# Sink maxima and softmax denominator sums of a hybrid decoder layer as one-source reductions on VectorE

## The chip, the cores and the metric

The kernel runs on the 8 cores of one Trainium2 chip, one launch, and each core does one eighth of the query tokens. The metric is the device time of the slowest core in microseconds (us).

## The reference, cut to what matters

One layer (Griffin-style): an adaptive RMSNorm, one input projection, two attention branches of 8 heads each, gates, an output projection, and a final RMSNorm. All arithmetic is float32. The two places that the change touches are the softmax maximum of the sliding-window branch (with a learned sink per head) and the softmax denominators of both branches:

```python
# sliding window, 8 query heads, window 128
sink = sinks.astype(jnp.float32).reshape(SWA_KV_HEADS, SWA_GROUP)[None, None, :, :, None, None]
m = jnp.maximum(jnp.max(logits, axis=-1, keepdims=True), sink)
p = jnp.exp(logits - m)
denom = jnp.sum(p, axis=-1, keepdims=True) + jnp.exp(sink - m)
out = jnp.einsum('bnkgqs,bnskd->bnqkgd', (p / denom).astype(v.dtype), v_band)
# forgetting attention, 8 heads, causal over 2048 keys
logits = logits + cqb[..., None] - ck
p = jax.nn.softmax(logits, axis=-1)
```

## The kernel before

**Precision.** Every float32 product on TensorE is made of three products of rounded halves (hi and lo). So each weight unit, each block of probabilities and each projection is split: ScalarE (ACT in the rows) copies the rounded hi half, and VectorE (DVE) or GpSimd (POOL) subtracts it to get the lo half. For a weight unit, DVE makes the lo half of one column half and POOL of the other (L669, a helper: `lo = raw - hi`, both inputs in SBUF).

**Stages.** Each core has two blocks of 128 query tokens. The first stage (to about 216 us) makes keys and values of all tokens. Then come the projections of the own tokens (8 tiles, each 8 "pieces" of TensorE work), the 8 sliding heads (about 278 to 334 us), the 8 forgetting heads (to about 425 us), and the merge, the output projection and the norm (to the end).

**Order.** The function `second_stage` writes one list of steps by hand, and each engine's program goes through that list and does its part of each step, so the order on every engine is fixed, and semaphores hold them together. Between the sliding heads stand the last 32 pieces, the gate tiles' projection, as work for TensorE (PE): four of them for each head, matmuls at L1028, L1029 and L1030. For sliding head `i` the list has, in short:

```python
order.extend([("turn_p", i, 0), ("inverse", i)])
order.extend([("score", i + 1, 0)] if nxt else [("score", NH, c) for c in range(2)])
...
order.append(("exp", i + 1, 0))
```

with pieces of the projection, `split` steps (L669) and the value product between them.

- `score`: PE makes the logits in PSUM. DVE takes the maximum of each of the two blocks (L2019, a reduction over PSUM), and then (L2020) the maximum with the sink and the negation, into `neg_m`.
- `exp`: ACT waits for `neg_m`, and makes the probabilities `p` with their row sums in `den` (L1647), and the sink's term (L1650).
- `turn_p`: PE transposes the probabilities (L1344), ACT copies the hi half (L1670), DVE subtracts for the lo half (L2033, one input in PSUM).
- `inverse`: DVE adds up the denominator (L2043 for sliding heads, L2046 for forgetting heads), and takes the reciprocal (L2049); POOL scales the head's gate row by it (L980).
- `tile_out`: ACT copies a finished tile from PSUM (L1617) before PE may write to its banks again.
- `copy_k`: POOL copies half of the next but one forgetting head's keys (L960, two halves of 1024 columns back to back).

The lines on DVE that the change replaces are these:

```python
step_(nc.vector.reduce_max(part_max[:, r, 0:2], bank.rearrange("p (b k) -> p b k", b=2), AX.X))
nc.vector.tensor_scalar(neg_m[:, r, :], part_max[:, r, 0:2], sink[:, h:h + 1], -1.0, ALU.max, ALU.mult).then_inc(m_ready, 1)
step_(nc.vector.tensor_tensor(d3[:, 6:8], d3[:, 0:2], d3[:, 2:4], ALU.add))
step_(nc.vector.tensor_tensor(d3[:, 7:8], d3[:, 1:2], d3[:, 2:3], ALU.add))
```

`step_` makes the instruction raise a semaphore that DVE itself then waits for, so that the next one reads what this one wrote. In forgetting heads 9 and 10 (`U_OA` units) the list has a `split` right behind `inverse`, so DVE's L669 stands there behind L2046 and L2049. Heads are numbered 0 to 7 (sliding) and 8 to 15 (forgetting).

Of the kernel before, what the change touches and what calls it, by code (L numbers as in the profile page):

```python
# [20 lines left out]
ALU = mybir.AluOpType  # L21
ACT = mybir.ActivationFunctionType
AX = mybir.AxisListType
# [6 lines left out]
P = 128  # L30
# [4 lines left out]
NH = 8  # L35
# [65 lines left out]
def chain(eng, sem):  # L101

    count = [0]

    def step(instruction):
        count[0] += 1
        instruction.then_inc(sem, 1)
        eng.wait_ge(sem, count[0])
    return step
# [163 lines left out]
def build(nc, I, out):  # L273
# [48 lines left out]
    def sem(name):  # L322
        return stack.enter_context(nc.semaphore(name))

    with ExitStack() as stack:
        def sb(name, shape, dt=F32, on=stack):
            return on.enter_context(nc.sbuf_tensor(name, shape, dt))
# [7 lines left out]
        win_mask = sb("win_mask", [P, 4 * P], BF16)  # L335
        no_pred = sb("no_pred", [P, 1])
        sink = sb("sink", [P, NH])
        bf_row = sb("bf_row", [P, NH])
        ada_bias = sb("ada_bias", [P, KT])
        ada = sb("ada", [P, 3 * KT])  # L340
# [71 lines left out]
        with ExitStack() as second:  # L412
# [7 lines left out]
            p = sb("p", [P, 2, 6 * CH], F32, second)  # L420
            z = sb("z", [P, 2, 2 * W], F32, second)
            part_max = sb("part_max", [P, 2, 6], F32, second)
            neg_m = sb("neg_m", [P, 2, 2], F32, second)
# [20 lines left out]
        consts = sem("consts")  # L444
# [80 lines left out]
        m_ready = sem("neg_max_ready")  # L525
# [35 lines left out]
        RESIDUAL_PARTS = [slice(0, D)], [slice(0, CH), slice(CH, D)]  # L561
        K_TILES = W // P
        K_PAIRS = K_TILES // 2
        ONES, EARLY_CONSTS, CONSTS = 3, 13, 14
        SMALL = 6 * 16

        def tile_halves(n):
# [149 lines left out]
        with nc.Block() as block:  # L717
# [180 lines left out]
            def _(gp):  # L898
                made = [0]

                def const(instruction):
                    made[0] += 1
                    instruction.then_inc(consts, 1)
                    gp.wait_ge(consts, made[0])
# [35 lines left out]
                gp.wait_ge(small, SMALL)  # L940

                const(gp.tensor_scalar(win_mask[:, 0:P], win_mask[:, 0:P], no_pred[:, 0:1], 0.0, ALU.add, ALU.add))
                assert made[0] == CONSTS, made[0]
                for u in range(U_TILE, U_TILE + WD):
                    lo_unit(gp, nc.gpsimd, unit_lo, u, 1)
                for step, *what in order:
# [6 lines left out]
                    elif step == "copy_k":  # L953
                        h = what[0]
# [16 lines left out]
                    elif step == "inverse":  # L971
                        i = what[0]
                        kind, h = HEADS[i]
# [9 lines left out]
                    elif step == "head_out":  # L983
                        i = what[0]
                        kind, h = HEADS[i]
# [22 lines left out]
                    elif step == "rope_pair":  # L1008

                        b, twice = what  # L1010
# [701 lines left out]
            def _(dv):  # L1712
                step_ = chain(dv, dve)
# [217 lines left out]
                for step, *what in order:  # L1931
# [31 lines left out]
                    elif step == "rope_q":  # L1963
                        b = what[0]
# [46 lines left out]
                    elif step == "score":  # L2011
                        i, c = what
                        kind, h = HEADS[i]
                        r = i % 2
                        no = score_no[key]
                        bank = ps[:, score_bank[no], :]
                        dv.wait_ge(s_done, no + 1)
                        if kind == SWA:
                            step_(nc.vector.reduce_max(part_max[:, r, 0:2], bank.rearrange("p (b k) -> p b k", b=2), AX.X))  # L2019
                            nc.vector.tensor_scalar(neg_m[:, r, :], part_max[:, r, 0:2], sink[:, h:h + 1], -1.0, ALU.max, ALU.mult).then_inc(m_ready, 1)  # L2020
                        else:
                            bank = ps[:, score_bank[no]:score_bank[no] + 2, :].rearrange("p b c -> p (b c)")
                            if c == 0:
                                nc.vector.reduce_max(neg_m[:, r, 0:1], bank, AX.X, negate=True).then_inc(m_ready, 1)  # L2024
                            else:
                                last = nc.vector.reduce_max(part_max[:, r, c - 1:c], bank, AX.X)
                                if c == 2:
                                    step_(last)
                                    nc.vector.reduce_max(neg_m[:, r, 1:2], part_max[:, r, 0:2], AX.X, negate=True).then_inc(m_ready, 1)
# [5 lines left out]
                    elif step == "inverse":  # L2035
                        i = what[0]
                        kind, h = HEADS[i]
                        r = i % 2

                        d3 = den[:, i % 3, :]  # L2040
                        if kind == SWA:
                            dv.wait_ge(den_ready, i + 1)
                            step_(nc.vector.tensor_tensor(d3[:, 6:8], d3[:, 0:2], d3[:, 2:4], ALU.add))  # L2043
                        else:
                            dv.wait_ge(s_free, score_no["score", i, 2] + 1)
                            step_(nc.vector.tensor_tensor(d3[:, 7:8], d3[:, 1:2], d3[:, 2:3], ALU.add))  # L2046
                        if i >= 2:
                            dv.wait_ge(z_ready, i - 1)
                        nc.vector.reciprocal(rec[:, r, :], d3[:, 6:8]).then_inc(rec_ready, 1)  # L2049
# [2 lines left out]
                    elif step == "head_out":  # L2052
                        i = what[0]
                        kind, h = HEADS[i]
# [42 lines left out]
                    elif step == "residual":  # L2097

                        b, n = what
# [7 lines left out]
                    elif step == "roots":  # L2107
                        b = what[0]
# [10 lines left out]
                    elif step == "normalize":  # L2119
                        b = what[0]  # L2120
# [72 lines left out]
```

## Time and profile before

| what | value |
|---|---|
| device time, median of 3 runs | 472.19 us (471.7 to 472.4) |
| profiled execution, its own time | 471.97 us |
| its span on the slowest core (core 7) | 470.3 us |
| spans of the 8 cores | 468.4 to 470.3 us |
| busy share of the span: PE, DVE, ACT, POOL | 93%, 69%, 54%, 35% |

The device time of the profiled execution is 1.67 us more than the span from the first to the last instruction of its slowest core. PE's busy share is high, and its matmuls overlap each other in the records, so a stall of PE shows best as a distance between the starts of two neighbouring matmuls.

### The profile page before, as it was taken

Reading aid. Unit: us, or ns where it says so; the run is one execution under the profiler, and the core shown is the slowest. Engines: PE = TensorE matmul, PEld = TensorE weight load, DVE = VectorE, ACT = ScalarE, POOL = GpSimd, SP = SyncE. Lnnn points to the kernel's source line nnn. Section 1 sums busy time; section 2 is a strip of 40 time slices with the busy share of each in tenths; the row PEclk is TensorE's granted clock in tenths of the full one; section 3 lists DMA queues with packets and bytes.
Section 4 is the critical chain, followed back from the end, with each engine's and each line's share of the span. In section 5 each row is a group of like instructions: output and inputs, shape, how many; then the busy total and the mean of one; then the engine's idle time right before and its main releaser. Section 6 shows DMA issues by size and latency. Waiting matters only on the chain.

```text
span 470.3 us, 7867 instructions; the slowest of 8 cores (468.4 to 470.3 us)
## 1 busy us (share of the span) xinstructions
PE 439.1 (93%) x2834; PEld 386.1 (82%) x2834; DVE 325.4 (69%) x606; ACT 253.4 (54%) x467; POOL 165.6 (35%) x189
## 2 busy tenths in 40 slices
PE   3499999999999999999999999999989899999992
PEld 0398999999999999999877788877767677777882
DVE  1998558576767676635498555767679999736956
ACT  4577654251414142422664667766578878874522
POOL 3354630000000000020365835658455666356450
PEclk9999999999999999999999999999999999999998
DMA  7999584687957475423755444877974567928802
GB/s 214 316 326 348 156 267 96 175 239 183 286 135 233 118 237 157 108 71 78 220 183 171 153 139 137 243 217 253 289 258 180 187 213 256 330 81 275 275 1 89
DMA packets 48175, 92.77 MB, mean 197 GB/s; under 512 B 5301, under 2 KB 32373, under 8 KB 44918
## 3 DMA queue, kind: packets, MB, share of 16 engines
q1 hardware_dynamic: 48138, 92.27, 63.4%
q8 instruction: 23, 0.38, 0.3%
q14 instruction: 14, 0.11, 0.1%
HBM read 72.19 MB, written 20.07 MB: 196 GB/s over the span
## 4 chain that ended last, share of the span: by engine, by line
PE 59%; DVE 12%; DMA 10%; ACT 8%; issue 6%; POOL 3%; SPq 2%; DVEq 0%; ACTq 0%; POOLq 0%
PE ps L1028 11%; PE ps L1029 11%; PE ps L1030 11%; PE ps L1066 5%; PE ps L1067 5%; PE ps L1068 5%; DMA ada_b<-in_ada_t 4%; DMA ada_a<-in_ada_t 4%; PE ps L1344 2%; PE ps L1365 2%; ACT wd_hi L1436 2%; PE ps L1326 2%; DVE h_own L2033 1%; PE ps L1327 1%; DMA v_parts<-v_st 1%
## 5 line engine op out<-in xcount | busy, mean ns | idle before, releaser
L669 POOL TENSOR_TENSOR wd_lo<-raw,wd_hi 128x512 fp32r<-128x512 f32 (+1 forms) x39 | 56.0, 1437 | 202.0 <-ACT wd_hi L1436 183.0
L1028 PE MATMUL ps<-wd_hi,h_own 128*128 128x512 f32 (+1 forms) x144 | 56.4, 392 | 1.9 <-DVE wd_lo L669 1.4
L1030 PE MATMUL ps<-wd_hi,h_own 128*128 128x512 f32 (+1 forms) x144 | 54.9, 381 | 0.0
L1029 PE MATMUL ps<-wd_lo,h_own 128*128 128x512 f32 (+1 forms) x144 | 54.7, 380 | 0.0
L1436 ACT ACTIVATE wd_hi<-raw 128x512 fp32r<-128x512 f32 x64 | 38.6, 627 | 18.9 <-PE ps L1030 16.7
L669 DVE TENSOR_TENSOR wd_lo<-raw,wd_hi 128x512 fp32r<-128x512 f32 (+1 forms) x38 | 31.8, 838 | 24.2 <-ACT wd_hi L1436 16.1
L1490 ACT ACTIVATE k_hi<-ps 128x512 fp32r<-128x512 f32 x16 | 9.3, 600 | 56.7 <-PE ps L1068 56.7
L1344 PEld LDWEIGHTS ps<-ident,p 128*128 128x128 f32 x224 | 26.6, 140 | 12.1 <-issue 3.5
L1028 PE MATMUL ps<-wv_hi,h_odd 128*128 128x264 f32 (+1 forms) x128 | 36.3, 284 | 0.0
L1029 PE MATMUL ps<-wv_lo,h_odd 128*128 128x264 f32 (+1 forms) x128 | 36.2, 283 | 0.0
L1030 PE MATMUL ps<-wv_hi,h_odd 128*128 128x264 f32 (+1 forms) x128 | 36.1, 282 | 0.0
L1344 PE MATMUL ps<-ident,p 128*128 128x128 f32 x224 | 34.1, 275 | 1.8 <-DVE az L2066 0.8
L2033 DVE TENSOR_TENSOR h_own<-ps,h_own 128x512 fp32r<-128x512 f32 x48 | 31.7, 682 | 5.0 <-ACT h_own L1670 4.7
L1796 DVE TENSOR_TENSOR k_lo<-ps,k_hi 128x512 fp32r<-128x512 f32 x16 | 10.9, 692 | 34.6 <-ACT k_hi L1490 34.6
L1028 PEld LDWEIGHTS ps<-wd_hi,h_own 128*128 128x128 f32 x144 | 27.1, 188 | 7.2 <-DVE wd_lo L669 1.4
L1670 ACT ACTIVATE h_own<-ps 128x512 fp32r<-128x512 f32 x48 | 27.2, 596 | 8.2 <-PE ps L1344 8.2
L1030 PEld LDWEIGHTS ps<-wd_hi,h_own 128*128 128x128 f32 x144 | 27.0, 188 | 5.5
L1660 ACT ACTIVATE p<-ps,neg_m 128x1024 f32<-128x1024 f32 x24 | 26.9, 1119 | 8.0 <-DVE neg_m L2024 5.6
L1029 PEld LDWEIGHTS ps<-wd_lo,h_own 128*128 128x128 f32 x144 | 27.2, 189 | 4.2
L1066 PE MATMUL ps<-h_even,wk_hi 128*128 128x256 f32 x96 | 27.4, 285 | 0.0
L1028 PE MATMUL ps<-wv_hi,h_even 128*128 128x256 f32 (+1 forms) x96 | 27.4, 285 | 0.0
L1066 PE MATMUL ps<-h_odd,wk_hi 128*128 128x256 f32 x96 | 27.3, 284 | 0.0
(311 smaller groups left out, 1365.2 us busy)
## 6 DMA issues: line engine op xcount, KB each, us to landing
raw<-in_w_units SPq DMA_DIRECT2D x52, 512.0 KB, 4.9
v_parts<-v_st SPq DMA_DIRECT2D x16, 512.0 KB, 4.1
kA<-k_parts SPq DMA_DIRECT2D x8, 1024.0 KB
v<-v_parts SPq DMA_DIRECT2D x8, 1024.0 KB, 6.9
xt<-in_x_t SPq DMA_DIRECT2D x7, 1024.0 KB, 8.4
ada_b<-in_ada_t SPq DMA_DIRECT2D x8, 512.0 KB, 17.4
k_parts<-k_hi SPq DMA_DIRECT2D x64, 64.0 KB, 2.5
k_parts<-k_lo SPq DMA_DIRECT2D x64, 64.0 KB, 2.3
```

Source lines behind the costliest of these rows:

```text
L669: engine.tensor_tensor(lo[:, cols], raw_of(u)[:, cols], f32(hi[:, cols]), ALU.subtract).then_inc(done, 1)
L1028: nc.tensor.matmul(o, hi, w_hi, start=begin, stop=False)
L1029: nc.tensor.matmul(o, hi, w_lo, start=False, stop=False)
L1030: return nc.tensor.matmul(o, lo, w_hi, start=False, stop=end)
L1066: nc.tensor.matmul(o, wk_hi[:, k, cols], h[:, k, 0:PT_], start=begin, stop=False)
L1067: nc.tensor.matmul(o, wk_hi[:, k, cols], h[:, k, PT_:2 * PT_], start=False, stop=False)
L1068: return nc.tensor.matmul(o, wk_lo[:, k, cols], h[:, k, 0:PT_], start=False, stop=end)
L1344: last = nc.tensor.transpose(ps[:, turn_bank[key], s * P:(s + 1) * P], p[:, i % 2, a:a + P], ident[:])
L1436: nc.scalar.activation(wd_of(0, u)[:, cols], raw_of(u)[:, cols], ACT.Copy).then_inc(tile_hi, 1)
L1660: nc.scalar.activation(p[:, r, c * D:(c + 1) * D], ps[:, bank:bank + 2, :].rearrange("p b c -> p (b c)"), ACT.Exp, bias=neg_m[:, r, blk:bl ...
L1670: nc.scalar.activation(pt_of(n)[:, :, 0, :], ps[:, turn_bank[key], :].rearrange("p (s t) -> p s t", s=4), ACT.Copy).then_inc(turn_act, 1)
L2033: nc.vector.tensor_tensor(pt_of(n)[:, :, 1, :], ps[:, turn_bank[key], :].rearrange("p (s t) -> p s t", s=4), f32(pt_of(n)[:, :, 0, :]), AL ...
```

## The change

Three small instructions of DVE get another form, and a small table of constants is made for one of them.

- A table `swa_max` holds for each sliding head and each of the two blocks a pair: the block's maximum, and a copy of the head's sink. POOL writes the sink copies once, in the first stage, behind the mask of the window (two copies of 8 columns), and the constants' count that others wait for goes from 14 to 16.
- The maximum of each block (L2019 before) is written into the table, and `neg_m` (L2020 before, a tensor_scalar with the sink as a column of scalars) is now a negated reduce_max over the pair.
- The two sums of denominators (L2043 and L2046 before, tensor_tensor) are now tensor_reduce over the same numbers where they stand in `den`.
- DVE also waits for the constants ahead of each sliding head's maximum.

```diff
+        swa_max = sb("sliding_max_beside_sink", [P, NH, 2, 2])
...
-        ONES, EARLY_CONSTS, CONSTS = 3, 13, 14
+        ONES, EARLY_CONSTS, CONSTS = 3, 13, 16
...
                 const(gp.tensor_scalar(win_mask[:, 0:P], win_mask[:, 0:P], no_pred[:, 0:1], 0.0, ALU.add, ALU.add))
+                for b in range(2):
+                    const(gp.tensor_copy(swa_max[:, :, b, 1], sink[:]))
...
                         if kind == SWA:
-                            step_(nc.vector.reduce_max(part_max[:, r, 0:2], bank.rearrange("p (b k) -> p b k", b=2), AX.X))
-                            nc.vector.tensor_scalar(neg_m[:, r, :], part_max[:, r, 0:2], sink[:, h:h + 1], -1.0, ALU.max, ALU.mult).then_inc(m_ready, 1)
+                            dv.wait_ge(consts, CONSTS)
+                            step_(nc.vector.reduce_max(swa_max[:, h, :, 0], bank.rearrange("p (b k) -> p b k", b=2), AX.X))
+                            nc.vector.reduce_max(neg_m[:, r, :], swa_max[:, h], AX.X, negate=True).then_inc(m_ready, 1)
...
                             dv.wait_ge(den_ready, i + 1)
-                            step_(nc.vector.tensor_tensor(d3[:, 6:8], d3[:, 0:2], d3[:, 2:4], ALU.add))
+                            step_(nc.vector.tensor_reduce(d3[:, 6:8], d3[:, 0:4].rearrange("p (x b) -> p b x", b=2), AX.X, ALU.add))
...
                             dv.wait_ge(s_free, score_no["score", i, 2] + 1)
-                            step_(nc.vector.tensor_tensor(d3[:, 7:8], d3[:, 1:2], d3[:, 2:3], ALU.add))
+                            step_(nc.vector.tensor_reduce(d3[:, 7:8], d3[:, 1:3], AX.X, ALU.add))
```

No instruction of PE, ACT, DVE or the DMA queues changes its place. On DVE, the last denominator and maximum of the sliding stage (head 6's `inverse` and head 7's `score`) stood in these rows before; each row is a line, an operation, what it writes and reads, and the semaphores that it waits for:

```order
L2043 TENSOR_TENSOR den<-den 128x2 [waits denominators_ready]
L2049 RECIPROCAL rec<-den 128x2 [waits z_scaled,dve_steps]
L2019 TENSOR_REDUCE part_max<-ps 128x2 [waits scores_done]
L2020 TENSOR_SCALAR neg_m<-part_max,sink 128x2 [waits dve_steps]
L669 TENSOR_TENSOR wd_lo<-raw,wd_hi 128x512 [waits tile_unit_half_hi]
L2066 TENSOR_TENSOR az<-att,ps 128x256 [waits gated_lo_ready,head_ready,turned]
```

The same place of the changed kernel, whose lines are one to four higher:

```order
L2047 TENSOR_REDUCE den<-den 128x2 [waits denominators_ready]
L2053 RECIPROCAL rec<-den 128x2 [waits z_scaled,dve_steps]
L2023 TENSOR_REDUCE sliding_max_beside_sink<-ps 128x2 [waits consts,scores_done]
L2024 TENSOR_REDUCE neg_m<-sliding_max_beside_sink 128x2 [waits dve_steps]
L670 TENSOR_TENSOR wd_lo<-raw,wd_hi 128x512 [waits tile_unit_half_hi]
L2070 TENSOR_TENSOR az<-att,ps 128x256 [waits gated_lo_ready,head_ready,turned]
```

Nothing moved; the sum and the maximum became reductions, and the reduction over PSUM waits for one semaphore more.

## Rows read from the trace of the kernel before

**Rows 1.** Stages: stretch, length, busy us of PE, PEld, DVE, ACT, POOL; clock, DMA

```profile
280.00:330.00 50.00, 49.00 (x253) 39.76 (x253) 33.76 (x64) 35.64 (x85) 32.29 (x40) 1.00 0.67 202
340.00:410.00 70.00, 66.58 (x405) 51.85 (x404) 61.75 (x93) 56.16 (x101) 38.10 (x57) 1.00 0.68 237
```

**Rows 2.** Duration lines (ns, min/median/max) of the small DVE operations, by source line

```profile
L2020 DVE TENSOR_SCALAR neg_m<-part_max,sink x8: 228/494/782, 281.0 to 328.4; 128x2 f32<-128x2 f32 x8
L2043 DVE TENSOR_TENSOR den<-den x8: 321/356/1000, 284.9 to 333.6; 128x2 f32<-128x2 f32 x8
L2046 DVE TENSOR_TENSOR den<-den x8: 148/222/890, 350.0 to 414.9; 128x1 f32<-128x1 f32 x8
L2029 DVE TENSOR_REDUCE neg_m<-part_max x8: 154/155/156, 339.5 to 404.7; 128x1 f32<-128x2 f32 x8
```

**Rows 3.** Timeline (start us, duration us), DVE and POOL: a sum that waits

```profile
303.81 0.98 DVE L2043 TENSOR_TENSOR den<-den 128x2 f32<-128x2 f32 x1
...
303.48 1.29 POOL L669 TENSOR_TENSOR wd_lo<-raw,wd_hi 128x512 fp32r<-128x512 f32 x1
```

**Rows 4.** Timeline, DVE and POOL: a reduction beside a POOL operation

```profile
377.68 0.15 DVE L2029 TENSOR_REDUCE neg_m<-part_max 128x1 f32<-128x2 f32 x1
...
377.38 0.73 POOL L1002 TENSOR_TENSOR att<-g_st,moved 64x256 f32<-64x256 f32 x1
```

**Rows 5.** Timeline, DVE and POOL: a DVE operation between two of POOL

```profile
331.23 1.05 DVE L669 TENSOR_TENSOR wd_lo<-raw,wd_hi 128x512 fp32r<-128x512 f32 x1
...
330.99 0.74 POOL L1020 TENSOR_TENSOR az_lo<-az,az_hi 128x256 fp32r<-128x256 f32 x1
331.81 1.06 POOL L1005 TENSOR_TENSOR att<-moved 64x256 f32<-64x256 f32 x1
```

**Rows 6.** Waits in 280 to 330 us (total us, times, longest)

```profile
ACT p L1647 <- DVE neg_m L2020: 9.9, 7, 2.1
```

**Rows 7.** Timeline of PE in the sliding stage

```profile
287.46 0.63 PE L1344 MATMUL ps<-ident,p 128*128 128x128 f32 x4 [0.21 <-ACT p L1647]
...
306.61 0.39 PE L1028 MATMUL ps<-wd_hi,h_own 128*128 128x512 f32 x1
...
307.78 0.40 PE L1030 MATMUL ps<-wd_hi,h_own 128*128 128x512 f32 x1
308.37 0.63 PE L1344 MATMUL ps<-ident,p 128*128 128x128 f32 x4 [0.19 <-ACT p L1647]
...
323.09 0.40 PE L1030 MATMUL ps<-wd_hi,h_own 128*128 128x512 f32 x1
323.42 0.63 PE L1344 MATMUL ps<-ident,p 128*128 128x128 f32 x4
...
324.45 0.28 PE L1310 MATMUL ps<-wkB,qA_swa 128*128 128x256 f32 x1
325.17 0.50 PE L1028 MATMUL ps<-wd_hi,h_own 128*128 128x512 f32 x1 [0.44 <-ACT g_st L1617]
```

**Rows 8.** Timeline of DVE, POOL and PE around forgetting head 9

```profile
358.52 0.89 DVE L2046 TENSOR_TENSOR den<-den 128x1 f32<-128x1 f32 x1
359.44 0.17 DVE L2049 RECIPROCAL rec<-den 128x2 f32<-128x2 f32 x1
359.52 1.40 DVE L669 TENSOR_TENSOR wd_lo<-raw,wd_hi 128x512 fp32r<-128x512 f32 x1
...
362.64 1.21 DVE L2024 TENSOR_REDUCE neg_m<-ps 128x1 f32<-128x1024 f32 x1
...
358.36 2.02 POOL L960 CAST kB<-kA 64x1024 fp32r<-64x1024 f32 x2
...
365.14 0.50 PE L1326 MATMUL ps<-kA,qA_fox 128*128 128x512 f32 x1 [0.57 <-ACT p L1660]
```

**Rows 9.** Timeline: DVE behind the sum of head 11, and POOL's idle time

```profile
379.60 1.89 DVE L2033 TENSOR_TENSOR h_own<-ps,h_own 128x512 fp32r<-128x512 f32 x3 [0.17 <-ACT h_own L1670]
...
203.61 1.32 POOL L669 TENSOR_TENSOR wd_lo<-raw,wd_hi 128x512 fp32r<-128x512 f32 x1 [132.97 <-ACT wd_hi L1436]
```

## The prediction

> **What bounds the kernel now.** I read the page first (PE 93% busy), then the busy time by stage. In the sliding heads' stage PE is busy 49.00 of 50 us and DVE only 33.76; in the forgetting heads' stage PE has 66.58 and DVE 61.75 of 70 [rows 1]. So in the first stage a shorter DVE operation counts only where PE stalls behind it, and in the second DVE itself is nearly full.
>
> Next, the durations of the operations that change. L2020, two numbers per partition, takes 228 to 782 ns, the sum L2043 321 to 1000, and the sum L2046 148 to 890 [rows 2]. Work of that size should not spread so. The timeline says why: the sum at 303.81 us takes 0.98 us and ends at 304.79, just behind the POOL subtraction that ran from 303.48 to 304.77 [rows 3]. The engine waits inside its instruction, while POOL works; no semaphore shows it. A reduction, L2029, lasts 154 to 156 ns all eight times [rows 2], also at 377.68 us, in the middle of a POOL operation (377.38 to 378.11) [rows 4]. So the wait belongs to the form of the instruction, and the forms that the change puts in are those of L2029.
>
> Then, who waits for DVE. In the sliding stage ACT waits 9.9 us in seven waits for `neg_m` [rows 6], and PE's own stalls come from ACT: 0.21 us at 287.46 behind the probabilities; at 308.37, 0.59 us after the start before it, where the same pair at 323.09 and 323.42 takes 0.33, so 0.26 lost; and at 325.17, 0.72 us after a matmul whose like starts follow in 0.12, so 0.60 lost behind ACT's tile copy, which stands behind the probabilities in ACT's order [rows 7]. Two more, at 300.84 and 316.15, are like the second and smaller (0.14 each by the same measure). That is 1.35 us in all.
>
> **The change, part by part.**
>
> *The maxima (8 of L2020).* The new form reads four numbers instead of L2029's two and writes two instead of one. I take 0.16 us, L2029's 155 ns and a little. Bounds: 0.15 from below; from above L2020's own median of 0.49, if the reduction waited for POOL too. Saved: (0.49 - 0.16) x 8 = 2.6 us of DVE.
>
> *The sums (8 of L2043, 8 of L2046).* Again 0.16. At the median a sum of the sliding heads saves 0.2 us and one of the forgetting heads 0.06, and the longest save 0.84 and 0.73 [rows 2]; so it matters which ones are long, and what stands behind them.
>
> Here a rule speaks against the change. The Trainium skill (VectorE: DVE Perf Modes, Rules for kernel authors) calls tensor_reduce the slowest operation of VectorE, and advises against it on a hot path. By that page alone I would add time here. The row decides otherwise at this size: L2029's 155 ns stands beside 148 for the quickest L2046, a tensor_tensor [rows 2].
>
> *What that gives in the sliding stage.* Each head's exp can start earlier by what the sum and the maximum ahead of it lose. At 303.81 that is 0.82 and then, at the maximum behind it, up to 0.6. All five stalls of PE have ACT's wait for `neg_m` ahead of them and are shorter than what is given back, except the 0.21, which is about level. PE is the chain there, so what it doesn't stall comes off the end: 1.35 us. Bounds: 0 if ACT's earlier start is used up by its other waits (it waits for PE's pieces too), and 2 if small delays that I have not counted go as well.
>
> *What stays.* DVE's own L669 has two inputs in SBUF and waits for POOL as before. Where it stands behind L2020 the wait passes to it, and it ends when it did; only `neg_m` is earlier. That costs nothing, as nobody stalls for that half.
>
> *Forgetting heads.* Of the long L2046 waits, three stand where DVE next waits for ACT anyway: after the sum of head 11 DVE still sits idle 0.17 us before 379.60, until ACT's copy [rows 9]. They give nothing. Head 9 is different. There L2046 starts at 358.52, waits for the first half of POOL's key copy (358.36, two halves in 2.02 us), and ends at 359.41; L669 comes at 359.52, finds the second half, and ends at 360.92 [rows 8]. Without the first wait, the sum and the reciprocal (0.17) are over by 358.9 and L669 is already there when the first half ends, at about 359.38. Who goes first then? The rows have such a case: L669 on DVE asked at 331.23, during a POOL operation that ended at 331.73; it ended at 332.28, and the next POOL operation, from 331.81, took 1.06 instead of 0.73 [rows 4, 5]. The one that waits goes between. So L669 ends near 359.38 + 0.55 = 359.93 instead of 360.92: 0.99 us. DVE is the chain from there to L2024 at 362.64, and PE stalls 0.57 us behind it at 365.14 [rows 8], with two smaller stalls before; ACT and PE have other work at that point, so I take 0.95. Bounds: 0.7 (only the wait itself) and 1.0. In head 10 the sum falls between POOL's operations already and nothing is saved.
>
> *The last sliding head's sum* (0.63 us) stands ahead of the first forgetting maximum; PE works off its pieces there without a stall, so 0, or 0.47 if that cover is thinner than it looks.
>
> *The table and the wait.* POOL's two copies of 8 columns stand behind the mask in the first stage, where POOL then sits idle 133 us until 203.61 [rows 9]. Even 1 us each is hidden. DVE's wait for the constants was met some 200 us earlier; it adds at most 0.03 us to each of 8 heads, what lies between neighbouring instructions.
>
> **The sum.** 1.35 + 0.95 = 2.3 us. From the profiled execution's own 471.97 us (span 470.3) that makes 469.7. The median of the runs before is 0.22 above that execution, well inside the range.
>
> **The rivals.**
>
> *Half of it.* Only one of the two stages gives its time back. In the sliding stage ACT has waits of 0.4 to 0.7 us for PE's pieces, which may take what `neg_m` gives; or in head 9 POOL goes first and only 0.1 remains. Time: 470.6 (sliding alone) to 471.0 (head 9 alone).
>
> *More of it.* The stalls go, head 7's 0.47 counts, and the small delays with them: 2.3 + 0.47 + 0.3 = 3.1, so 468.9.
>
> *It does nothing.* The four-number reductions wait for POOL as the old forms do, for no row has a reduction of this very shape. Against that stand L2029's eight equal durations. Time: 472.0. The Trainium skill (SBUF — State Buffer, Who interferes with whom) says that on this chip tensor_reduce never contends with GpSimd; by that page this rival falls.
>
> *Slower.* DVE's L669, no longer held up by its neighbours, comes earlier and goes ahead of POOL. POOL is then late by 0.55 us each time, and with it its halves of the weights. Before, POOL's half of one unit is ready at 304.77 [rows 3] and PE first reads it at 306.61 [rows 7], 1.84 us later. It takes four such losses in a row without POOL catching up, and 1 us for each unit beyond: 473.0. POOL waits for ACT before most of its subtractions, which speaks against it.
>
> **How the numbers follow.** The forecast (both stages, 469.2 to 470.4) has 0.55; half of it 0.17; more of it 0.06; nothing 0.15; slower 0.07. A measurement here tells about 0.2% (0.9 us) from no change, so all of the first three are faster: 0.78. Same is 0.15, slower 0.07. The range goes from 468.6, below the case of more, to 471.6, which takes in half of it and the nearer part of nothing.
>
> **What the profile after would show.** L2024 (the new maximum), L2047 and L2050 (the new sums) each at 0.15 to 0.18 us in all 24, whatever POOL does. ACT's wait for `neg_m` down from 9.9 to near 5 us. PE's stall behind `g_st` (0.44 us in its row) gone, and those behind the probabilities. In head 9, L670 right behind a short sum, over 0.9 us or so after it starts, and POOL's second key copy later by half a us. The forecast is wrong if the new forms spread as the old did, if the sliding stage from 280 us to the first forgetting maximum is not more than 1 us shorter, or if head 9 keeps its length.

## The result, and the profile after

| | device time, median | n |
|---|---|---|
| before | 472.92 us | 20 |
| changed | 471.31 us | 20 |

The ratio of changed to before is 0.9958, with a 95% interval of 0.9944 to 0.9971: 2.0 us faster, 1.4 to 2.6 by the interval. The forecast was 2.3. The medians of the table, over all 20 executions each, lie 1.6 us apart. In some executions the cores of one die (four of the eight) or of both show a lower granted clock and take longer; the ratio leaves these out (2 of 20 before, 1 of 20 changed), and seven of the kernels below (max_only, sums_only, fox_sum_only, one_column, max_only_2, sums_only_2, four_pool_copies), which had no others, get no device time and are compared by stage, on the less disturbed die, whose granted clock was 0.99 to 1.00 in the stages compared.

The page of the changed kernel is that of its slowest core, core 0:

```profile
span 470.7 us, 7873 instructions; the slowest of 8 cores (466.0 to 470.7 us)
PE 439.5 (93%) x2830; PEld 388.0 (82%) x2834; DVE 320.3 (68%) x606; ACT 253.3 (54%) x467; POOL 165.2 (35%) x191
```

The shares say nothing new, and the span is no shorter than before's 470.3 us. The cores' spans say more:

```profile
core 0: 470.7 us, clock 0.993
core 1: 466.5 us, clock 0.996
...
core 7: 466.1 us, clock 0.994
```

Seven of the eight are at 466 to 468 us, where before had 468.4 to 470.3. Core 0 lost its time long before the changed code. Its timeline of PE, and its waits from 225 to 285 us (total, times, longest):

```profile
248.65 0.80 PE L1031 MATMUL ps<-wd_hi,h_own 128*128 128x512 f32 x1 [2.90 <-DVE wd_lo L670]
```

```profile
ACT wd_hi L1439 <- DMA raw<-in_w_units: 2.9, 1, 2.9
```

One weight unit's transfer came late, and ACT, DVE and PE stood behind it. Behind these 2.90 us without a matmul core 0's granted clock was 0.50 from 249 to 251.5 us (the lower level, 1.2 GHz), and its matmuls start 0.43 us apart there where they start 0.23 apart at 1.00. Core 1 has 0.16 us at that place. So I read the rest from core 7, as the rows before were, and measure stages by distances between starts that no early delay can touch. The marks are DVE's reductions over PSUM. Timeline of DVE before, core 7 (first sliding maximum, second and third forgetting maxima):

```profile
280.26 0.69 DVE L2019 TENSOR_REDUCE part_max<-ps 128x2 f32<-128x512 f32 x1
...
343.83 1.22 DVE L2024 TENSOR_REDUCE neg_m<-ps 128x1 f32<-128x1024 f32 x1
...
352.71 1.23 DVE L2024 TENSOR_REDUCE neg_m<-ps 128x1 f32<-128x1024 f32 x1
```

and of the changed kernel, core 7, with the fourth (before's stands at 362.64 in [rows 8]):

```profile
279.06 0.69 DVE L2023 TENSOR_REDUCE sliding_max_beside_sink<-ps 128x2 f32<-128x512 f32 x1
...
340.28 1.23 DVE L2028 TENSOR_REDUCE neg_m<-ps 128x1 f32<-128x1024 f32 x1
...
349.15 1.23 DVE L2028 TENSOR_REDUCE neg_m<-ps 128x1 f32<-128x1024 f32 x1
...
358.39 1.21 DVE L2028 TENSOR_REDUCE neg_m<-ps 128x1 f32<-128x1024 f32 x1
```

From the first to the second mark (the sliding stage, below) before takes 343.83 - 280.26 = 63.57 us, the changed kernel 61.22. Head 9, from the third to the fourth, takes 9.93 and 9.24. Medians over the eight cores, worked out in the same way:

| us | before | changed | difference |
|---|---|---|---|
| sliding stage | 63.59 | 61.22 | -2.37 |
| head 8 | 8.88 | 8.88 | 0 |
| head 9 | 9.93 | 9.24 | -0.69 |
| head 10 | 9.92 | 9.90 | -0.02 |
| heads 8 to 15, second to last maximum | 55.72 | 55.04 | -0.68 |
| last maximum to the end | 70.67 | 70.72 | +0.05 |

Apart from one core each (0 after, 2 before), the cores agree within 0.02 us in the sliding stage of the changed kernel and within 0.06 in that of before. So a core is 3.0 us shorter where the change works. The device time, which is that of the slowest core, got 2.0 of that. What lies ahead of the first mark varies by core and run with the transfers: 278.4 to 280.3 us before, 278.9 to 283.5 after.

The operations themselves. Duration lines (ns, min/median/max) of the changed kernel, core 7; they answer to [rows 2]:

```profile
L2024 DVE TENSOR_REDUCE neg_m<-sliding_max_beside_sink x8: 157/157/158, 279.8 to 325.0; 128x2 f32<-128x4 f32 x8
L2047 DVE TENSOR_REDUCE den<-den x8: 145/147/147, 283.5 to 330.3; 128x2 f32<-128x4 f32 x8
L2050 DVE TENSOR_REDUCE den<-den x8: 144/145/147, 346.5 to 410.7; 128x1 f32<-128x2 f32 x8
```

All 24 are flat to 3 ns, where the old ones reached 782, 1000 and 890. ACT's waits for the maximum, 278 to 328 us, answer to [rows 6]:

```profile
ACT p L1650 <- DVE neg_m L2024: 3.9, 4, 1.8
```

And busy time by stretch, against [rows 1]:

```profile
280.00:330.00 50.00, 50.00 (x265) 41.86 (x264) 32.15 (x64) 36.86 (x87) 34.66 (x44) 1.00 0.73 224
340.00:410.00 70.00, 66.89 (x409) 52.62 (x407) 60.22 (x94) 57.49 (x102) 36.16 (x55) 1.00 0.65 227
```

PE, 49.00 of 50 us before, has no idle time left in the first stretch, with 12 more matmuls in it.

Head 9 in the changed kernel, DVE, POOL and ACT of core 7, against [rows 8]:

```profile
354.96 0.14 DVE L2050 TENSOR_REDUCE den<-den 128x1 f32<-128x2 f32 x1
355.14 0.17 DVE L2053 RECIPROCAL rec<-den 128x2 f32<-128x2 f32 x1
355.23 1.45 DVE L670 TENSOR_TENSOR wd_lo<-raw,wd_hi 128x512 fp32r<-128x512 f32 x1
...
355.09 2.48 POOL L963 CAST kB<-kA 64x1024 fp32r<-64x1024 f32 x2
...
351.99 0.60 ACT L1682 ACTIVATE g_st<-ps 128x512 f32<-128x512 f32 x1
...
353.03 0.73 POOL L996 TENSOR_TENSOR g_st<-g_st 128x256 f32<-128x256 f32 x1 [4.74 <-ACT g_st L1682]
```

The sum is short, L670 follows, waits for POOL's first half and runs before the second: POOL's pair takes 2.48 us for 2.02. But counted from the third mark POOL's casts begin at 5.94 us, where before had 358.36 - 352.71 = 5.65. The cause stands two rows on: POOL's L996 starts 0.44 us after ACT's copy ends at 352.59. In head 10 the same pair has 0.14:

```profile
361.22 0.60 ACT L1682 ACTIVATE g_st<-ps 128x512 f32<-128x512 f32 x1
...
361.96 0.73 POOL L996 TENSOR_TENSOR g_st<-g_st 128x256 f32<-128x256 f32 x1 [2.42 <-ACT g_st L1682]
```

### The profile page after: what moved, and what is told of

Its sections match the earlier page's. It is cut to its first block, busy times and chain, and to the rows that moved or that the text cites. A ratio compares the mean times of both kernels' runs of the same rounds, so it can differ in the third digit from the quotient of the medians.

```text
span 470.7 us, 7873 instructions; the slowest of 8 cores (466.0 to 470.7 us)
## 1 busy us (share of the span) xinstructions
PE 439.5 (93%) x2830; PEld 388.0 (82%) x2834; DVE 320.3 (68%) x606; ACT 253.3 (54%) x467; POOL 165.2 (35%) x191
## 4 chain that ended last, share of the span: by engine, by line
PE 67%; DVE 8%; DMA 7%; SPq 5%; issue 4%; POOL 4%; ACT 4%; DVEq 0%; POOLq 0%; ACTq 0%
PE ps L1031 13%; PE ps L1032 13%; PE ps L1033 13%; PE ps L1069 5%; PE ps L1070 5%; PE ps L1071 5%; DMA ada_b<-in_ada_t 4%; SPq L761 3%; PE ps L1347 3%; PE ps L1368 2%; PE ps L1329 1%; DVE h_own L2037 1%; SPq L727 1%; DMA v_parts<-v_st 1%; DVE neg_m L2028 1%
## 5 line engine op out<-in xcount | busy, mean ns | idle before, releaser
L670 POOL TENSOR_TENSOR wd_lo<-raw,wd_hi 128x512 fp32r<-128x512 f32 (+1 forms) x39 | 55.4, 1422 | 206.2 <-ACT wd_hi L1439 187.5
L670 DVE TENSOR_TENSOR wd_lo<-raw,wd_hi 128x512 fp32r<-128x512 f32 (+1 forms) x38 | 33.6, 886 | 30.1 <-ACT wd_hi L1439 21.9
```

The lines of the kernel that those rows point to most:

```text
L670: engine.tensor_tensor(lo[:, cols], raw_of(u)[:, cols], f32(hi[:, cols]), ALU.subtract).then_inc(done, 1)
```

## The experiments

Three questions stood after the result: is it the form of the instruction that waits, or the work; why did the sliding stage give 2.37 us and not 1.35; why did head 9 give 0.69 and not 0.95.

### One part alone

max_only is the changed kernel with the two sums as they were:

```diff
-step_(nc.vector.tensor_reduce(d3[:, 6:8], d3[:, 0:4].rearrange("p (x b) -> p b x", b=2), AX.X, ALU.add))
+step_(nc.vector.tensor_tensor(d3[:, 6:8], d3[:, 0:2], d3[:, 2:4], ALU.add))
...
-step_(nc.vector.tensor_reduce(d3[:, 7:8], d3[:, 1:3], AX.X, ALU.add))
+step_(nc.vector.tensor_tensor(d3[:, 7:8], d3[:, 1:2], d3[:, 2:3], ALU.add))
```

> The changed kernel with both sums put back as tensor_tensor; only the sliding maximum runs over the table. The stretch from the first sliding maximum to the second forgetting maximum took 63.59 us before and 61.22 after (median of 8 cores). Theory A (the old forms wait for GpSimd, and PE gets back its stalls behind ACT, each no more than it is long): the maximum alone moves exp by 0.33, 0.07, 0.07, 0.61, 0.61, 0.62, 0.34 us in heads 0 to 6, so the stretch is 1.4 to 1.6 us shorter, near 62.1, and head 9 keeps 9.93 us; the old sums still spread from 0.32 to 1.0 us. Rival B (the gain goes by the number of instructions taken from the wait): a third of it, 0.8 us, 62.8. Device time 0.3% less by A.

sums_only is the kernel before with both sums as reductions (the `+` and `-` above exchanged), without the table; fox_sum_only has only the second, of the forgetting heads.

> The kernel before with both sums as tensor_reduce, the maximum as before. Theory A: the sums alone move exp by 0.17 to 0.2 us in four heads and by 0.8 in heads 4 and 6, so the stretch from the first sliding to the second forgetting maximum is 1.7 to 2.0 us shorter, near 61.8; with max_only that is more than the whole 2.37, as both pay for the same stalls. Head 9 goes from 9.93 to 9.24 us or less. Rival B (parts add up): 2.37 less what max_only gave. Device time 0.5% less by A.

> The kernel before with only the forgetting heads' sum as tensor_reduce. Asked: why head 9 gave 0.69 us and not 0.95. In the profile after, the start of POOL's addition behind ACT's copy of head 8 is 0.44 us after that copy's end where all others are 0.14, and so POOL's key copy and DVE's subtraction behind it are 0.3 us late. Theory C: that is a matter of where POOL's program stands (two more instructions than before), so without them head 9 takes 8.95 us here. Rival D: the 0.3 comes from the shorter sum itself, and head 9 takes 9.24. By both the sliding stretch stays at 63.59.

Measured, in us, on cores 0 to 3 (medians; before and changed on all eight cores of their own profiles):

| | sliding stage | head 9 |
|---|---|---|
| before | 63.59 | 9.93 |
| max_only | 61.64 (-1.95) | 9.26 |
| sums_only | 61.50 (-2.09) | 8.98 |
| fox_sum_only | 63.60 (0) | 8.96 |
| changed | 61.22 (-2.37) | 9.24 |

Both parts gave more than was expected of them (1.4 to 1.6 and 1.7 to 2.0 us), by 0.35 and 0.1 us that no run explains. The two parts overlap: 1.95 and 2.09, but 2.37 together. Whichever of two neighbouring waits goes, most of the exp's delay goes with it, since PE needs only a few tenths at each place. The form that stays still waits. Duration lines of max_only and of sums_only, core 0:

```profile
L2047 DVE TENSOR_TENSOR den<-den x8: 322/360/1257, 296.3 to 343.3; 128x2 f32<-128x2 f32 x8
```

```profile
L2020 DVE TENSOR_SCALAR neg_m<-part_max,sink x8: 228/308/1041, 292.1 to 337.6; 128x2 f32<-128x2 f32 x8
```

Their longest, 1257 and 1041 ns, are above before's, as the remaining one now comes earlier into POOL's operation. ACT's waits for the maximum (max_only 290 to 345 us, and sums_only):

```profile
ACT p L1650 <- DVE neg_m L2024: 6.4, 6, 2.0
```

```profile
ACT p L1647 <- DVE neg_m L2020: 6.6, 7, 1.9
```

6.4 and 6.6 lie between before's 9.9 and the 3.9 of both together.

Head 9 went against the expectation. max_only has the old sum there, so 9.93 was expected, and it still gives 0.67. Its DVE, POOL and ACT, core 0:

```profile
368.19 0.15 DVE L2050 TENSOR_TENSOR den<-den 128x1 f32<-128x1 f32 x1
...
368.46 1.47 DVE L670 TENSOR_TENSOR wd_lo<-raw,wd_hi 128x512 fp32r<-128x512 f32 x1
...
365.22 0.60 ACT L1682 ACTIVATE g_st<-ps 128x512 f32<-128x512 f32 x1
...
366.28 0.74 POOL L996 TENSOR_TENSOR g_st<-g_st 128x256 f32<-128x256 f32 x1 [5.07 <-ACT g_st L1682]
...
368.35 2.48 POOL L963 CAST kB<-kA 64x1024 fp32r<-64x1024 f32 x2
```

POOL starts its L996 0.46 us after ACT's end, so the casts begin at 368.35, after the old sum is over in 0.15. So the sum meets nobody. In fox_sum_only, core 0, POOL is on time (0.14 us after 368.68), the casts start before the sum, and the new form alone gives 0.97:

```profile
368.08 0.60 ACT L1679 ACTIVATE g_st<-ps 128x512 f32<-128x512 f32 x1
...
368.82 0.74 POOL L993 TENSOR_TENSOR g_st<-g_st 128x256 f32<-128x256 f32 x1 [4.76 <-ACT g_st L1679]
...
370.89 2.50 POOL L960 CAST kB<-kA 64x1024 fp32r<-64x1024 f32 x2
...
371.04 0.14 DVE L2046 TENSOR_REDUCE den<-den 128x1 f32<-128x2 f32 x1
...
371.30 1.20 DVE L669 TENSOR_TENSOR wd_lo<-raw,wd_hi 128x512 fp32r<-128x512 f32 x1
```

So two kernels without the table (sums_only, fox_sum_only) are on time, and two with it (changed, max_only) are late. max_only_2 and sums_only_2 are max_only and sums_only once more on another chip. They gave no device time, which was what they were expected to give, but they show whether chip or kernel sets head 9.

> The same kernel as max_only, for its device time at full clock. In max_only the sliding stretch was 61.64 us and head 9 took 9.26 on the four cores of the less disturbed die; if those hold here, a core is 1.95 + 0.67 = 2.6 us shorter than before, some 0.55% of the device time.

> The same kernel as sums_only, for its device time at full clock. With its sliding stretch of 61.5 us and head 9 of 8.98 a core is 2.1 + 0.95 = 3.05 us shorter than before, some 0.65% of the device time.

They gave 61.63 and 61.49 for the sliding stage and 9.26 and 8.94 to 8.99 for head 9 (cores 4 to 7): the kernel sets it.

### Is it the form? One column at a time

one_column keeps before's tensor_scalar and gives it one number per partition, twice:

```diff
-nc.vector.tensor_scalar(neg_m[:, r, :], part_max[:, r, 0:2], sink[:, h:h + 1], -1.0, ALU.max, ALU.mult).then_inc(m_ready, 1)
+for bb in range(2):
+    last = nc.vector.tensor_scalar(neg_m[:, r, bb:bb + 1], part_max[:, r, bb:bb + 1], sink[:, h:h + 1], -1.0, ALU.max, ALU.mult)
+last.then_inc(m_ready, 1)
```

> The kernel before with L2020 written as two tensor_scalar instructions of one column each, with the same sink as a scalar column; sums as before. It asks what in L2020's form makes it wait. Theory E (a mode that is open to operations on an even number of elements from one SBUF source): one element has no such mode, so both take 0.15 us whatever POOL does, and the sliding stretch is some 1.2 us shorter than 63.59. Rival F (the scalar column counts as a second SBUF source): the first of each pair waits as L2020 did (up to 0.78 us), and the stretch is as before or up to 1 us longer.

Duration line and one row of the timeline, core 0:

```profile
L2021 DVE TENSOR_SCALAR neg_m<-part_max,sink x16: 204/210/217, 293.8 to 340.1; 128x1 f32<-128x1 f32 x16
```

```profile
370.16 0.90 DVE L2048 TENSOR_TENSOR den<-den 128x1 f32<-128x1 f32 x1
```

Same operation, same sink operand, and none of 16 waits; the old sum in the same kernel still does. One was expected to take 0.15 us and takes 0.21. Two of them cost 0.42 us, 0.26 more than one reduction, and the sliding stage is 62.4 us: 1.2 gained, as expected, where max_only gains 1.95; head 9 stays at 9.93. So tensor_scalar does not wait as such: two numbers wait, one does not. The Trainium skill (VectorE: DVE Perf Modes, Mode 2×_2P) says that a one-source operation from SBUF is split in halves over both read ports when its outermost dimension longer than one is even, or odd and equal for source and destination. It also says (SBUF — State Buffer, Who interferes with whom) that GpSimd and such an operation take turns, each holding the shared ports for a whole instruction. The traces agree as far as they show it: 228 to 782 ns for two numbers beside POOL, 204 to 217 for one. The ports themselves are in no row, and no run here has three numbers or more.

pool_free keeps before's forms and takes POOL's work away instead: DVE makes the whole lo halves of the 30 late units.

```diff
-    vector_both = (U_OB + 1, U_OB + 2)
+    vector_both = (*range(U_TILE + WD, U_OA), U_OB + 1, U_OB + 2)
```

> The kernel before with the old forms throughout; DVE makes the whole lo half (1024 columns) of the 30 tile units from the third on, and POOL none of them. It asks whether POOL's work is what the old forms wait for. Theory A: L2020 near 0.16 to 0.23 us and L2043 near 0.16 in the heads where POOL has nothing else to do then, medians under 0.25 us (0.49 and 0.36 before); the longest waits are gone. Rival: the spread comes from DVE's own stream or from DMA, and it stays at 0.23 to 0.78 and 0.32 to 1.0. The sliding stretch itself may become longer by DVE's extra 0.5 us in each unit.

Duration lines, core 0:

```profile
L2020 DVE TENSOR_SCALAR neg_m<-part_max,sink x8: 228/228/228, 280.1 to 328.8; 128x2 f32<-128x2 f32 x8
L2043 DVE TENSOR_TENSOR den<-den x8: 143/150/391, 284.4 to 334.3; 128x2 f32<-128x2 f32 x8
```

With POOL out of the way the old maximum is flat too, 228 ns in all eight, and the old sum takes 143 to 151 ns in six of eight; two still take 385 and 391, and these are the ones that meet an operation POOL still has (the sum at 290.21 us ends at 290.60, and POOL's L1005 runs from 289.84 to 290.58). The 228 and the 150 are their own price: the reduction saves 0.07 us on the maximum and nothing on the sum, and the rest of the old median and the long cases went with POOL's work. The stage is 64.68 us, 1.1 longer than before, because DVE then does POOL's halves, and the one time was 473.93 us.

### Why head 9 gave less: the table's copies

table_by_dve takes the sink copies from POOL's program and gives them to DVE's, in the first stage; DVE's wait for the constants goes with them.

```diff
-                for b in range(2):
-                    const(gp.tensor_copy(swa_max[:, :, b, 1], sink[:]))
...
+                    for b in range(2):
+                        step_(nc.vector.tensor_copy(swa_max[:, :, b, 1], sink[:]))
...
-                            dv.wait_ge(consts, CONSTS)
```

> All three new forms, but the sink copies are written by VectorE (two copies in the first stage, where it makes the angles), so POOL's program and the count of constants are as in the kernel before, and DVE's extra wait is gone. In max_only head 9 went to 9.26 us with the old form of its sum, and in sums_only and fox_sum_only to 8.98; in the first POOL's addition behind ACT's copy began 0.46 us after that copy's end, in the others 0.15. Theory C (POOL's two more instructions put a 0.3 us hold there): here it starts after 0.15 us, head 9 takes 8.98, the sliding stretch 61.22 as after, and the kernel is 0.26 us shorter than after, 3.3 us on a core against before. Rival D (the hold comes with the table or the shorter stage): 9.24 again.

one_pool_copy writes the table with a single broadcast copy on POOL, four_pool_copies writes each of the two twice (`for b in (0, 1, 0, 1)`).

> The changed kernel with the sink copies written by one POOL instruction (a broadcast over the two blocks) where it has two. By theory C the hold in head 9 hangs on where an instruction stands in POOL's program: with one more than before it may be there (9.24) or not (8.98), or lie behind another instruction; with rival D it is 9.24. The sliding stretch is 61.22 either way.

> The changed kernel with each of POOL's two sink copies made twice, four instructions where one_pool_copy has one. With none or one more instruction than before POOL's addition in head 9 began 0.15 us after ACT's copy, with two 0.44. Theory C (a place in POOL's program): with four the hold has moved to another instruction or is there still, and head 9 is 8.98 or 9.24, with nothing between. If head 9 grew with the number of copies (9.5 and more), their number and not their place would be the cause.

| | copies on POOL | sliding stage | head 9 | device time |
|---|---|---|---|---|
| changed | 2 | 61.22 | 9.24 | 471.31 |
| table_by_dve | 0 | 61.19 | 8.99 | 470.14 (n = 8; ratio to before 0.9958, 0.994 to 0.9976) |
| one_pool_copy | 1 | 61.21 | 8.99 | 469.82, one run |
| four_pool_copies | 4 | 61.22 | 8.99 | none |

The 0.25 us of head 9 are read from the stages alone. The device times of the column come from different chips, and against before on its own chip table_by_dve has the same ratio as the changed kernel, 0.9958; so no run shows that device time gained from moving the copies.

ACT's copy and POOL's L996 in head 9, in table_by_dve, core 0 (0.15 us apart), and in four_pool_copies, core 5 (0.15 too):

```profile
351.92 0.60 ACT L1680 ACTIVATE g_st<-ps 128x512 f32<-128x512 f32 x1
...
352.67 0.73 POOL L994 TENSOR_TENSOR g_st<-g_st 128x256 f32<-128x256 f32 x1 [4.74 <-ACT g_st L1680]
```

```profile
354.18 0.60 ACT L1682 ACTIVATE g_st<-ps 128x512 f32<-128x512 f32 x1
...
354.93 0.73 POOL L996 TENSOR_TENSOR g_st<-g_st 128x256 f32<-128x256 f32 x1 [3.85 <-ACT g_st L1682]
```

That POOL's delay grows with the copies falls: with none, one and four it is on time, with two it is late (0.44 to 0.46 us), and that on all cores of each kernel. What is left is the place of this instruction in POOL's program, which every added instruction shifts by one.

pool_free, which has no table and 58 fewer instructions of POOL than before, bears that out. There the same operation is on time in head 9 and late in head 14, by 0.45 us, on all eight cores. ACT and POOL of core 0:

```profile
402.57 0.60 ACT L1679 ACTIVATE g_st<-ps 128x512 f32<-128x512 f32 x1
...
403.62 0.73 POOL L993 TENSOR_TENSOR g_st<-g_st 128x256 f32<-128x256 f32 x1 [4.51 <-ACT g_st L1679]
```

Counted through POOL's instructions in the traces, its waits on semaphores with them, the late one is the 193rd in each of the four kernels that have one (changed, max_only and its repetition, pool_free). In no other kernel is this operation the 193rd (head 9's is the 191st with no copy, the 192nd with one, the 195th with four), and in none is it late. So the place counts, and not the table. Why that place costs 0.3 us no run here shows; it stays open.

### A version that beats both

If DVE's L670 has to wait for POOL's key copy anyway, POOL may as well make that half too. table_by_dve_early_by_pool builds on table_by_dve and gives POOL the whole lo halves of the units that are rounded in heads 9 and 10:

```diff
-    vector_lo = [u for u in split_units if u >= U_TILE]
+    vector_lo = [u for u in split_units if u >= U_TILE and u not in ROUNDED_EARLY]
...
-                        lo_unit(gp, nc.gpsimd, unit_lo, what[0], 1)
+                        lo_unit(gp, nc.gpsimd, unit_lo, what[0], None if what[0] in ROUNDED_EARLY else 1)
```

> As table_by_dve, and the lo halves of the two weight units that are split in heads 9 and 10 are made by POOL alone, as one subtraction of 1024 columns each, so that DVE's subtraction of 512 columns, which waits for POOL's key copy, is gone from these heads. Theory G (DVE's subtraction and its wait lengthen these heads; POOL has 3 us of idle time in each): head 9 goes from 8.98 to 8.9 and head 10 from 9.90 to 8.9 to 9.1 us, 1.0 us or so less than table_by_dve, 4.2 us on a core against before. Rival H: POOL, with 2.5 us more to do, is late with the next head's addition, and the heads stay at 9.5 or above.

Device time 468.63 us (n = 6), ratio to before 0.9931 (0.9915 to 0.9947): 3.3 us faster, and 1.5 us below table_by_dve on the same chip. By the stages a core is 4.1 us shorter than before, 0.75 shorter than in table_by_dve. Head 9 takes 8.88 us, as head 8 and as expected; head 10 takes 9.27, from 9.91, where 8.9 to 9.1 was expected. Timeline (POOL, then DVE) and waits, core 0:

```profile
367.65 2.40 POOL L670 TENSOR_TENSOR wd_lo<-raw,wd_hi 128x1024 fp32r<-128x1024 f32 x1
...
363.66 0.42 DVE L2071 TENSOR_TENSOR az<-att,ps 128x256 f32<-128x256 f32 x1 [0.38 <-POOL att L1003]
```

```profile
PE ps L1345 <- DVE az L2071: 0.8, 3, 0.3
```

What is left in head 10 is no longer DVE's L670: DVE waits for POOL's `att`, and PE for what DVE makes of it. Head 12, which has no such unit, has the same 9.28. That this wait is what keeps head 10 above 9.1 is read from these rows, and no run tests it.

## Why the prediction was right, and where it was not

**The operations.** The wait belongs to the form: shown, by 24 flat durations, by one_column and by pool_free. The prices taken, 0.16 us, came out at 0.157 and 0.145 to 0.147. What the Trainium skill says of tensor_reduce (VectorE: DVE Perf Modes, Rules for kernel authors), that it is VectorE's slowest operation, shows in no row at this size: 157 ns beside 228 for the old maximum, 145 to 147 beside 143 to 150 for the old sums where nothing holds them up. The rival in which nothing happens fell.

**The sliding stage: 1.35 us was too small, and so was its bound of 2.** The path was right (DVE's wait, ACT's `neg_m`, PE's stalls), and the size was not. Shifts of PE's starts, aligned to the first sliding maximum, give the gain at each place (before's time of the place):

| place | counted | measured |
|---|---|---|
| 287.46 | 0.21 | 0.30 |
| 300.84 | 0.14 | 0.25 |
| 308.37 | 0.26 | 0.40 |
| 316.15 | 0.14 | 0.23 |
| 325.17 | 0.60 | 0.48 |
| 282.68, 312.37 to 313.01, 323.42 | 0 | 0.44 |
| 336.88 to 337.21 (head 7's sum) | 0 | 0.27 |
| sum | 1.35 | 2.37 |

Two mistakes made it. First, the yardstick: a start of L1344 0.33 us after L1030's, at 323.09 and 323.42 [rows 7], was taken as free. The same pair in the changed kernel, PE of core 7:

```profile
320.37 0.39 PE L1033 MATMUL ps<-wd_hi,h_own 128*128 128x512 f32 x1
320.60 0.60 PE L1347 MATMUL ps<-ident,p 128*128 128x128 f32 x4
```

It takes 0.23: the yardstick held 0.10 of stall itself, and the three places measured with it (300.84, 308.37, 316.15) came out short by about that. Second, losses of one to two tenths at other places, which were counted at nothing, and head 7's sum, which I had put at 0 with 0.47 as its bound. At 325.17 the error went the other way: the 0.60 came from a yardstick of 0.12, and the same pair still takes 0.28 in the changed kernel (321.60 to 321.88), which leaves 0.44.

**Overlap.** The maximum and the sum ahead of it were taken together and not added up place by place; max_only and sums_only, 1.95 and 2.09 for 2.37 together, show that this was needed.

**Head 9: 0.95 us, measured 0.69.** The handover (DVE's waiting L670 between POOL's two casts) came as said, and the pair's 2.48 us for 2.02 with it. Where nothing disturbs it, it gives what was worked out: 0.94 in table_by_dve, 0.97 in fox_sum_only. But the step "even 1 us each is hidden", which costed the two table copies at nothing, failed. Their time is hidden (they start at 69.22 us on core 7); their effect 284 us later is not: POOL starts L996 0.44 us after its releaser instead of 0.14, the casts and L670 are 0.29 later, and the old sum would have met nobody either. So in the changed kernel the new sum is worth 0.02 us in head 9 (9.26 to 9.24), and the gain there comes through the shift: head 9's 0.69, just under its bound of 0.7, came by another way than the one given.

**Heads 10 and 11, ACT's waits.** Nothing in them, as said (-0.02). ACT's wait for the maximum was expected near 5 us and is 3.9.

**The slower rival** (DVE ahead of POOL, POOL late) did not come: the reordering costs POOL half a us in head 9, and no stage is longer by more than 0.05.

**The sum.** Forecast 2.3, a core's stages gave 3.0, and the device 2.0. The mis-sized terms went +1.02 and -0.26. That 2.0 is so near 2.3 is in part luck: in the stages the kernel did what the rival "more of it" said (3.1), which had 0.06, and as a time 471.3 lies above the window of the forecast (to 470.4) and even above "half of it" (470.6 to 471.0). Of the 1.6 us between 469.7 and 471.3, 0.95 is that the kernel before has a median of 472.92 in these runs and not the 471.97 of its profiled execution.

Between the stages and the device lie what comes ahead of the first sliding maximum and which core is last. The chip that ran both table_by_dve and before shows it: there the middle core went from 469.2 to 466.2 us, 3.0 shorter, but the slowest core lay 1.2 us behind the middle before and 2.2 after (medians of 12 and 8 executions). The forecast added up a core and took the slowest core for it. Why the cores lie further apart is not shown. Whether the changed kernel is also slower there by some tenths (the median first mark is 280.02 us against 279.21, in one execution each, with spreads of 2 us and more) is not settled.

## What to carry to other kernels

A tiny operation whose duration spreads may be waiting inside its instruction, as here; compare its minimum and its neighbours on the other engine, and change its form before its place (a reduction was free of the wait here, and so was tensor_scalar on one number at a time; tensor_tensor waited even on one number). Add up the gain on one core, and then ask whether the slowest core gets it. Measure stalls against a pair that is free in every copy of the pattern, not against the best one of the traces, and price both of two neighbouring waits together. An instruction added to an idle stretch of an engine can shift another one's start much later, so look at the starts behind it, or put it elsewhere.

## What the runs showed of the hardware

- DVE and POOL hand over in the middle of a group: a waiting DVE operation runs between two POOL casts issued back to back, and the pair takes 2.48 us for 2.02.
- tensor_scalar on two numbers per partition in SBUF lasts 228 ns with POOL's subtractions gone (pool_free) and up to 1041 beside them (sums_only, core 0); on one number 204 to 217 beside them (one_column, core 0). tensor_tensor on two numbers with both inputs in SBUF lasts 143 to 151 ns in six of eight cases of pool_free, and up to 1257 beside POOL's work (max_only, core 0). tensor_reduce of two or four numbers lasts 139 to 160 on every core of every kernel that has it in these places.
- POOL's L993 or L996 starts 0.14 to 0.15 us after ACT's copy ends wherever it does not stand behind other work of POOL, and 0.44 to 0.46 us after it where it is the 193rd instruction of POOL in the trace (changed, max_only, max_only_2, pool_free; all eight cores of each).
- Behind 2.90 us without a matmul the granted clock of the changed kernel's core 0 was 0.50 (1.2 GHz) from 249 to 251.5 us, with starts 0.43 us apart for 0.23.
